# A decoder layer on 8 cores: masks on TensorE, gate weight copies, phase and norm steps in other places, two gate sums earlier

**Profiler page.** How to read it: one execution, slowest core, us unless ns; L and a number is a source line. 1 busy time by engine, 2 the same in 40 slices (tenths; PEclk the granted TensorE clock), 3 DMA queues, 4 the chain that set the end, 5 groups by cost and what they waited for, 6 DMA issues and landing times.

```text
span 1253.1 us, 20786 instructions; the slowest of 8 cores (1236.0 to 1253.1 us)
## 1 busy us (share of the span) xinstructions
PE 1157.6 (92%) x7496; PEld 595.2 (48%) x7496; DVE 695.9 (56%) x980; ACT 396.9 (32%) x532; POOL 309.8 (25%) x324
## 2 busy tenths in 40 slices
PE   4799889898999966779999999999999999999997
PEld 3564464555556533434444444444444444444443
DVE  5797957777776739955254646563621341153125
ACT  4562343334523234554225253341111111101110
POOL 4303634355454423303216163230000000000000
PEclk9899999999999978989999999999999999999999
DMA  9936989998696988668336338975274136226002
GB/s 158 195 101 154 120 149 124 133 147 105 93 99 93 112 179 268 212 247 280 108 101 218 113 133 238 256 245 176 84 255 165 50 131 223 101 67 235 35 18 84
DMA packets 53811, 188.21 MB, mean 150 GB/s; under 512 B 6256, under 2 KB 21360, under 8 KB 44400
## 3 DMA queue, kind: packets, MB, share of 16 engines
q1 hardware_dynamic: 40256, 120.78, 29.9%
q0 software_dynamic: 10288, 53.51, 29.0%
q10 hardware_dynamic: 3168, 12.58, 2.6%
HBM read 197.39 MB, written 58.18 MB: 204 GB/s over the span
## 4 chain that ended last, share of the span: by engine, by line
PE 75%; DMA 9%; DVE 7%; issue 4%; ACT 3%; POOL 1%; DVEq 0%; ACTq 0%; SPq 0%; POOLq 0%
PE ps L1145 24%; PE ps L1166 12%; PE ps L834 7%; PE ps L1070 7%; PE ps L885 6%; PE ps L1112 4%; DMA gtb<-w_gate 4%; PE ps L940 2%; PE ps L1085 2%; PE ps L1080 2%; PE ps L852 2%; DMA GH<-gtb 2%; DMA glog<-GS 2%; PE ps L871 2%; PE ps L1055 1%
## 5 line engine op out<-in xcount | busy, mean ns | idle before, releaser
L1145 PE MATMUL ps<-xT,WF 128*128 128x512 bf16 x1408 | 304.7, 379 | 0.0
L1145 PEld LDWEIGHTS ps<-xT,WF 128*128 128x128 bf16 x1408 | 137.7, 98 | 165.6
L834 PE MATMUL ps<-xT,WB 128*128 128x512 bf16 x768 | 180.0, 381 | 10.6 <-DVE RC L355 5.0
L753 DVE TENSOR_TENSOR AT<-ps,SG 128x512 bf16<-128x512 f32 x88 | 60.9, 692 | 208.9 <-PE ps L1145 204.2
L1166 PE MATMUL ps<-Wdn,AT 128*128 128x512 bf16 x704 | 152.6, 379 | 0.0
L1505 POOL TENSOR_SCALAR_AFFINE_SELECT PB<-PB 128x512 bf16<-128x512 bf16 x150 | 100.8, 691 | 135.3 <-ACT PB L1213 135.2
L1389 ACT ACTIVATE SG<-ps 128x512 f32<-128x512 f32 x88 | 52.6, 597 | 225.8 <-PE ps L1145 222.3
L1213 ACT ACTIVATE PB<-ps 128x1024 bf16<-128x1024 f32 (+1 forms) x96 | 80.1, 834 | 129.8 <-PE ps L852 128.3
L834 PEld LDWEIGHTS ps<-xT,WB 128*128 128x128 bf16 x768 | 70.7, 98 | 91.5 <-issue 19.7
L1166 PEld LDWEIGHTS ps<-Wdn,AT 128*128 128x128 bf16 x704 | 68.8, 98 | 83.1 <-issue 0.2
L885 PE MATMUL ps<-WB,xT 128*128 128x256 bf16 x768 | 99.2, 287 | 5.7 <-issue 3.4
(11 more groups left out here) (162 smaller groups left out, 1407.9 us busy)
## 6 DMA issues: line engine op xcount, KB each, us to landing
WF<-ffb SPq DMA_DIRECT2D x44, 1024.0 KB, 9.1
WG<-gtb SPq DMA_DIRECT2D x24, 512.0 KB, 4.3
ffb<-w_ff POOLq DMA_DIRECT2D x11, 1024.0 KB, 47.6
hscr<-HT ACTq DMA_DIRECT2D x16, 512.0 KB, 6.9
XJ<-hscr SPq DMA_DIRECT2D x16, 512.0 KB, 5.2
WB<-w_qkv POOLq DMA_DIRECT2D x5, 1536.0 KB, 14.4
out<-PRE SPq DMA_DIRECT2D x15, 512.0 KB, 2.7
XJ<-x POOLq DMA_DIRECT2D x12, 512.0 KB, 3.6
```

The costliest lines, as they stand in the source:

```text
L753: e.tensor_tensor(out=AT[:, f, :], in0=PS[1 + 2 * (f % 2)], in1=SG[:], op=ALU.mult).then_inc(v_at, 1)
L834: ins = e.matmul(PS[bank], lhsT=WB[it % 2][:, kt, off:off + 128], rhs=xT[:, kt, tc * 512:(tc + 1) * 512], start=(kt == 0), stop=(kt == NKT ...
L1145: ins = e.matmul(PS[2 * (f % 2) + which], lhsT=WF[kk % NWS][:, kt, which, (f % 2) * 128:(f % 2) * 128 + 128], rhs=xT[:, kt, qt * 512:(qt + ...
```

**Starting point.**

| | before |
|---|---|
| median of 3 executions | 1251.24 us (1247.71 to 1251.73) |
| the profiled execution | 1254.63 us; span 1253.1 us on the slowest core (cores 1236.0 to 1253.1) |
| busy: PE, DVE, ACT, POOL | 1157.6, 695.9, 396.9, 309.8 us |
| PE in 40 slices | 4799889898999966779999999999999999999997 |
| DVE in 40 slices | 5797957777776739955254646563621341153125 |
| PEclk in 40 slices | 9899999999999978989999999999999999999999 |

**Task.**

```python
proj = x @ w_in              # q, k, v of 3 dilation groups x 8 heads, ssm input, gate logits
q, k = apply_rope(q, pos), apply_rope(k, pos)
for g, (window, dilation) in enumerate(((128, 1), (512, 4), (2048, 16))):
    scores = where(valid, q @ k.T / sqrt(64), -1e30)     # causal, sliding, dilated
    o_g, lse_g = softmax(scores) @ v, logsumexp(scores)
attn = sum(softmax(lses)[..., None] * outs)
y_attn = attn @ w_attn_br
y_s = s5_ssm(u, ...)         # complex diagonal scan, 64 states, 32 groups of 16 channels
glu = gelu(y_s) @ w_glu
y_ssm = (glu[:512] * sigmoid(glu[512:])) @ w_ssm_br
gates = sigmoid(gate_logits + b_gate)
h = layer_norm(alpha * x + (gates[0] * y_attn + gates[1] * y_ssm) @ w_out)
out = layer_norm(alpha * h + (silu(h @ w_ff_gate) * (h @ w_ff_up)) @ w_ff_down)
```

**Modification.**

- The masks of pass 5 are made by TensorE: a matmul of the identity with a tile MK (0 or -1e30, filled once by GpSimd) starts each score sum; GpSimd's masks of that pass are gone. The score matmuls of this pass go by key block, half, head.
- The copies of the gate weights (`gtb`) are issued in pass 3, ahead of two feed-forward copies; two other feed-forward copies move to pass 4.
- The phase steps of quarters 0 and 1 go to blocks 10 to 13 of pass 0 (two per block), those of 2 and 3 to the same blocks of pass 1; the sines go to blocks 1 and 3 of passes 1 and 2. Four norm steps of passes 2 and 3 move by two blocks.
- Two gate sums of the second chunk are computed between the state space's outputs, and no longer in the mixing of chunk 1.

```diff
-    PHASE_STEPS = {(q // 2, 1 + 4 * (q % 2) + step): (q, step) for q in range(4) for step in range(4)}
-    PHASE_SINES = {(q // 2, 5 + 4 * (q % 2)): q for q in range(4)}
+    PHASE_STEPS = {(pair, 10 + step): [(2 * pair, step), (2 * pair + 1, step)] for pair in range(2) for step in range(4)}
+    PHASE_SINES = {(q // 2 + 1, 1 + 2 * (q % 2)): q for q in range(4)}
...
-    NORM_LN = {(2, 5): (0,), (2, 7): (1,), (2, 9): (2,), (2, 11): (3,), (2, 13): (4,), (2, 15): (5,), (3, 1): (6,),
-               (3, 3): (7,), (5, 5): (0,), (5, 7): (1,), (5, 9): (2,), (5, 11): (3,), (5, 13): (4,), (5, 15): (5,)}
+    NORM_LN = {(2, 5): (0,), (2, 7): (1,), (2, 9): (2,), (2, 11): (3,), (2, 15): (4,), (3, 1): (5,), (3, 3): (6,),
+               (3, 5): (7,), (5, 5): (0,), (5, 7): (1,), (5, 9): (2,), (5, 11): (3,), (5, 13): (4,), (5, 15): (5,)}
...
             chunk_outputs(e, q)
             if q:
                 turn_outputs(e, q - 1)
+            if q < 2:
+                gate_unit(e, 16 + q)
...
-        for hh in range(4):
-            for ki, kb in enumerate(key_blocks(it, bi)):
+        kbs = key_blocks(it, bi)
+        if it == 5:
+            if bi == 0:
+                e.wait_ge(g_mk, 3)
+            for ki, kb in enumerate(kbs):
+                osl = slice(ki * 128, (ki + 1) * 128)
+                for hh in range(4):
+                    e.matmul(PSALL[:, hh, osl], lhsT=ident[:], rhs=MK[:, ki + 2 - len(kbs), :], start=True, stop=False)
+                for half in range(2):
+                    for hh in range(4):
+                        ins = e.matmul(PSALL[:, hh, osl], lhsT=block_cols(Kg[1][32 * hh:32 * hh + 32, half, :], d, kb),
+                                       rhs=block_cols(Qg[1][32 * hh:32 * hh + 32, half, :], d, bi),
+                                       start=False, stop=(half == 1), tile_position=(32 * hh, 0))
+        for hh in range(4 if it < 5 else 0):
+            for ki, kb in enumerate(kbs):
...
-        e.wait_ge(g_sel, n_masks[it, bi])
+        if it < 5:
+            e.wait_ge(g_sel, n_masks[it, bi])
+        else:
+            e.wait_ge(a_exp, 81 + bi)
...
     def gate_unit(e, u):
         e.wait_ge(d_gh[u % 3], 16 * (u // 3 + 1))
-        if u:
+        if u >= 16:
+            e.wait_ge(v_acc, 79 + u)
+        elif u:
             e.wait_ge(a_gst, u)
         else:
             e.wait_ge(a_vev, 48)
+        tc = u // 16
         for kt in range(NKT):
-            ins = e.matmul(PS[7], lhsT=GH[u % 3][:, kt, :], rhs=xT[:, kt, 0:512], start=(kt == 0), stop=(kt == NKT - 1))
+            ins = e.matmul(PS[u - 12 if tc else 7], lhsT=GH[u % 3][:, kt, :], rhs=xT[:, kt, tc * 512:(tc + 1) * 512],
+                           start=(kt == 0), stop=(kt == NKT - 1))
...
-            for kk in {1: (0, 1, 2), 2: (3, 4, 5, 6), 3: (7, 8, 9, 10)}.get(it, ()):
+            if it == 3:
+                for n in range(0, 8, 2):
+                    e.dma_start(out=gtb[n:n + 2], in_=w_gate_d[n:n + 2]).then_inc(d_cg, 16)
+            for kk in {1: (0, 1, 2), 2: (3, 4, 5, 6), 3: (7, 8), 4: (9, 10)}.get(it, ()):
                 e.dma_start(out=ffb[kk], in_=w_ff_d[kk]).then_inc(d_cf, 16)
             if it == 4:
-                for n in range(0, 8, 2):
-                    e.dma_start(out=gtb[n:n + 2], in_=w_gate_d[n:n + 2]).then_inc(d_cg, 16)
                 e.dma_start(out=fdb, in_=w_fd_d[:, 14:22, :]).then_inc(d_cd, 16)
```

More of the change, by code:

```diff
@@ L112, in build_program @@
     A0 = fixed.word
+    MK = at("MK", 8256, [128, 2, 128], BF16)
     KP = ssmc[:, 0:17]
@@ L245, in build_program @@
                                                     sem("p_km"), sem("a_km"), sem("a_wd"))
-    a_ec, g_hp0 = sem("a_ec"), sem("g_hp0")
+    a_ec, g_hp0, g_mk = sem("a_ec"), sem("g_hp0"), sem("g_mk")
     p_bu, p_y, a_gel, p_yt = sem("p_bu"), sem("p_y"), sem("a_gel"), sem("p_yt")
@@ L376, in accumulate @@
             e.tensor_tensor(out=dst, in0=src, in1=dst, op=ALU.add).then_inc(v_acc, 1)
-    PHASE_STEPS = {(q // 2, 1 + 4 * (q % 2) + step): (q, step) for q in range(4) for step in range(4)}
-    PHASE_SINES = {(q // 2, 5 + 4 * (q % 2)): q for q in range(4)}
+    PHASE_STEPS = {(pair, 10 + step): [(2 * pair, step), (2 * pair + 1, step)] for pair in range(2) for step in range(4)}
+    PHASE_SINES = {(q // 2 + 1, 1 + 2 * (q % 2)): q for q in range(4)}
     def phases_step(e, it, bi):
-        if (it, bi) in PHASE_STEPS:
-            q, step = PHASE_STEPS[it, bi]
+        for q, step in PHASE_STEPS.get((it, bi), ()):
             if (q, step) == (1, 0):
@@ L402, in norm_mul @@
         if (hq, m) == (1, 6):
-            e.wait_ge(p_gate, 16)
+            e.wait_ge(p_gate, 18)
         e.wait_ge(a_nexp, 8 * hq + m + 1)
@@ L607, in y_out @@
     def y_out(e, q):
+        if q == 0:
+            e.wait_ge(p_gate, 17)
         for hb in range(2):
@@ L1059, in mixing @@
                 n = tc * 8 + dt
-                if tc:
-                    e.wait_ge(d_wg[n % NWG], 16 * ((n - 8) // NWG + 1))
-                for br in range(2 if tc else 0):
+                if n > 8:
+                    e.wait_ge(d_wg[n % NWG], 16 * ((n - 8) // NWG + (0 if n % NWG == 2 else 1)))
+                for br in range(2 if n > 8 else 0):
                     if tc >= 3 and dt == 0:
                         e.wait_ge(v_ht, 4 * (tc - 2))
[L1065 to L1068, removed]
+                    e.wait_ge(a_gate, 2 * n + br - 1)
                     for kt in range(NKT):
@@ L1464, in pool_program @@
             for bi in range(16):
-                mask(e, it, bi)
+                if it < 5:
+                    mask(e, it, bi)
+                if (it, bi) == (4, 12):
+                    e.wait_ge(v_gen, V["turn", 3])
+                    e.memset(MK[:], 0.0).then_inc(g_mk, 1)
+                    e.wait_ge(g_mk, 1)
+                    for ki, sg in enumerate((-1, 1)):
+                        mv = MK[:, ki:ki + 1, :]
+                        e.affine_select(out=mv, in_=mv, pattern=[[0, 1], [sg, 128]], base=0, channel_multiplier=-sg,
+                                        compare_op=ALU.is_ge, fill=-1e30).then_inc(g_mk, 1)
                 if it == 5 and bi in (4, 8, 13):
@@ L1485, in load_kernels @@
         if q == 0:
-            e.wait_ge(p_qk, 80)
+            e.wait_ge(p_qk, 85)
         elif q == 1:
-            e.wait_ge(p_pv, 80)
+            e.wait_ge(p_pv, 87)
         elif q == 2:
@@ L1629, in load_gh @@
                 e.wait_ge(p_gate, u - 2)
-            e.dma_start(out=GH[u % 3][:], in_=gtb[u // 2, :, u % 2, :, :]).then_inc(d_gh[u % 3], 16)
+            e.dma_start(out=GH[u % 3][:], in_=gtb[u // 2 % 8, :, u % 2, :, :]).then_inc(d_gh[u % 3], 16)
         e.wait_ge(d_cg, 64)
@@ L1645, in sp_program @@
             store_gate_sum(u)
-            if u < 13:
+            if u < 15:
                 load_gh(u + 3)
@@ L1683, in load_wg @@
                 e.wait_ge(p_gate, 2 * (n - NWG) + 2)
+                if n == 14:
+                    e.wait_ge(a_gate, 6)
             e.dma_start(out=WG[n % NWG][:], in_=gtb[n % 8]).then_inc(d_wg[n % NWG], 16)
@@ L1705, in sp_program @@
             load_gate_sums(n)
-        for n in range(8, 32):
+        for n in range(9, 32):
             load_wg(n)
```

**Outcome.**

| | before | after |
|---|---|---|
| median | 1250.76 us (1247.71 to 1251.73) | 1276.46 us |
| profiled execution | 1254.63 us, span 1253.1 | 1273.05 us, span 1271.4 |

The forecast was 1244 us with a range of 1226 to 1262. One execution of after, at 1356.28 us, was disturbed and does not count in the ratio.

What follows compares the result with a forecast made beforehand. TensorE was taken to pace most attention passes, VectorE the last, with the scan beside it. Gains of about 22 us less a 15 us loss gave net 7 us: 1244 us, range 1226 to 1262.

Steps and rivals of the forecast that it cites:

- the size of the loss: Stores of the sines awaited by VectorE's first norm product, block 5 of pass 2: stand 5 to 30 us, 15 us taken.
- a smaller one in pass 1: Block 10 of the second pass: a smaller wait of the same kind for stores of the sines, no size of its own.
- its other case of 1262 us: Both stores land after 38 us or more; VectorE stands about 30 us in third pass, 10 in second; slower had chance 0.32.
- The gain from moving the phase steps: Attention passes: steps leave crowded blocks and sines find inputs ready; 8 us taken of TensorE's 4.7, 1.9 and 7.3 us waits.
- The gate copies: Last attention pass: gate weights issued a pass earlier, so the scan starts near 451 instead of 461 us, a gain of 10 us.
- The masks: Last attention pass: masks moved from GpSimd to TensorE make VectorE operations quieter, a gain of 2 us at most.
- The two gate sums: Mixing stage: two gate sums of 3.45 us leave it, one filling an idle gap of 2.4 us; a gain of 2 us.

**Why the prediction was wrong.**

**The main cause.** The kernel became 2.0% slower (1.0201, 1.0165 to 1.0236) because the sines of the state space's phases, and with them the stores of 768 KB each that free the ECB tiles, were issued shortly before VectorE has to have them landed. VectorE stood 20.5 us in pass 1, at the first phase step of the fourth quarter, and 33.5 us in pass 2, at the first norm product, whose destination lies over ECB. (A stand is a wait without work.) TensorE stood 18.4 and 33.2 us behind it. With phase steps, sines and norm steps alone put back the kernel took 1245.55 us; with these alone moved it took 1289.18 us, against 1253.78 before on the same chip; with only the first norm product moved eight blocks later, the others behind it, the wait of 33.2 us was gone and it took 1248.43 us. The stand of pass 1 was not taken away by itself.

**The step that failed: the size of the loss.** The prediction saw the wait at the norm product in block 5 and put it at 5 to 30 us of VectorE. It named a smaller one in pass 1, and took 15 us for both. They measured 54.0 us of VectorE's time and 51.6 us of TensorE's. Two things were wrong in the term.

The first is the value that was taken. The prediction read one range of 12.2 to 38.0 us for the landing. In the trace of before, the two stores of pass 0 took 20.5 and 12.2 us, with the weight copies' queue at 59.2% of the DMA engines' time (149 to 182 us), and the two of pass 1 took 38.0 and 34.1 us, with that queue at 85.6% (217 to 273 us). The changed kernel's stores are issued in passes 1 and 2, among such copies (91.4% of the time from 186 to 242 us and 79.8% from 262 to 320), so the upper end was the one to take. With 38 us the prediction's own working gives stands of 30 and 10 us, its other case of 1262 us; 25 of the 37 us that were missing lie in this choice.

The second is the pair. The sines now run two blocks apart, and two stores are issued 7 us apart in each pass, where the nearest two of before lay 18 us apart. They took 25.8 and 48.1, and 30.2 and 42.9 us. The mean of each pair, about 37 us, is that of pass 1 before (36.1); but VectorE waits for the second of a pair. So the wait in pass 1 could not be small: the phase step was ready 28 us after the issue of a store that took 48.1.

**Why the stores are slow.** With the four weight copies of pass 2 issued two passes later, the two stores of that pass landed in 11.2 and 6.2 us and VectorE no longer waited for them. (The kernel took 1275.13 us all the same, in a single execution, because TensorE then waited 28.9 us for the gate weights in pass 5.) In the whole change the copies' queue had 319 packets at 79.8% of 16 engines in 58 us, or 0.798 * 16 * 58 / 319 = 2.3 us a packet on average; the stores' queue had 288 at 6.8%, 0.22 us a packet. The two stores have 18 packets per engine, and took from 263.7 to 313.4 us, 2.8 us for each. In the same time the copies' queue had 294 packets, 18.4 per engine: about one packet of the copies for each of the stores'. The Trainium skill, page "DMA: Bandwidth & Descriptors", section "Queues, rings and completion order", says that an engine goes round its queues and changes only after a whole packet. The trace agrees with it: 18.4 packets against 18, and 2.8 us a turn against 2.3 + 0.22, an estimate from the average packet.

**The gain from moving the phase steps: right in kind, too small.** The forecast took 8 us from the waits for VectorE and ScalarE. Pass 0 alone became 12.4 us shorter. With the steps alone moved it is as short (53.5 us on average over the eight cores in both kernels, 65.5 before). The waits that went, in the window 121 to 186 us of before, were 8.2 us; after has none up to 174 us. The other 3.7 us are shorter busy time: 56.69 us for 556 matmuls at a granted clock of 0.95 before, 52.95 us for 558 at 1.00 after. The forecast counted the waits and left this out.

**The gate copies: right for their pass, with less of it in the kernel's time.** The forecast was 10 us from the gate weights no longer waited for, with the load of UL as the new limit of the first scan input. Averaged over the eight cores pass 5 was 76.6 us long before, and 67.4 with the gate copies early but steps and masks as before: 9.2 us. The first scan input is computed 6.0 us after the issue of that load there, 5.3 us in the whole change and 17.6 us before. The gate copies, the masks and the two gate sums together were forecast at 14 us; the change without its steps brought 6.8 us at the slowest core, and 9.3 us on the mean of the eight cores. Passes 3 and 4, into which copies were moved, are together 2.7 us longer on that mean and pass 2 is 2.8 us shorter; what holds the rest back at the slowest core stays open.

**The masks: right that they matter little.** The forecast was 2 us at most. With the masks back on GpSimd the ratio to before was 0.995 instead of 0.9946. Norm products take 674 ns with the masks on TensorE and 995 with them back, but pass 5 takes 67.2 and 67.4 us; that TensorE now has the mask matmuls to do was not tried by itself as the reason.

**The two gate sums: right.** The forecast was 2 us. From the end of pass 5 to the first GLU product it is 33.6 us against 33.5, with the two sums now in it, and from that product to the end it is 2.5 us less.

**The sum.** Gains of 22 us were forecast. On the slowest cores pass 0 gives 12.4 us, pass 5 14.6 and mixing 2.5, together 29.5. Passes 1 and 2 lose 41.9 us: the two stands of 51.6, less 9.7 us by which the rest of these passes became shorter. Passes 3 and 4 lose another 6.7, whose cause stays open. The sign was lost on one term.

**What to carry to other kernels.**

When a producer is moved closer to the wait for its store, price the store by its landing with the same neighbours in the same stretch, count how many stores share its queue (the second of two 7 us apart took 42.9 and 48.1 us, the first 30.2 and 25.8), and compare that with the time from issue to the wait; what the landing takes beyond that time is a stand of the waiting engine, and here of TensorE behind it (54.0 and 51.6 us). Gains of a tidy placement (12.4 us in pass 0 here) come with it only if the far end of the chain, here a tile's reuse, gets its slack as well: the same sines with the norm steps eight blocks later took 31 us less. Bulk copies that are moved out of a stretch must be followed to where they go: with four of them issued two passes later the store's wait was gone, and TensorE waited 28.9 us for the gate weights instead.

**What the runs showed of the hardware that was not expected.**

- A store of 768 KB takes 6.2 to 11.2 us to land with four of the bulk copies out of its stretch, and 25.8 to 48.1 us beside them, while its own packets occupy the engines for the same time (6.6% and 6.8% of the window 262 to 320 us).
- While TensorE stood in pass 2 its granted clock fell to 0.50 (1.2 GHz) and was 0.64 in the six microseconds in which it began again. In these windows of the changed kernel the clock is the number after the five engines' busy times:

```profile
286.00:292.00 6.00, 0.00 (x0) 0.00 (x0) 0.00 (x0) 0.00 (x0) 0.00 (x0) 0.52 1.09 129
...
304.00:310.00 6.00, 0.00 (x0) 0.00 (x0) 0.00 (x0) 0.00 (x0) 0.00 (x0) 0.50 0.69 104
...
316.00:322.00 6.00, 4.61 (x21) 2.05 (x22) 5.20 (x9) 0.98 (x2) 2.77 (x3) 0.64 0.01 3
```

- With the masks of pass 5 on GpSimd the norm products take 995 ns on average instead of 674, the scan 481 instead of 407 and the products of BGS and EQ 744 instead of 687, and yet the pass ends no later (67.4 and 67.2 us, mean of eight cores).
